# An eight-chunk raw weight ring, and twenty weight sums moved from VectorE to GpSimd

## The diff under test

The ring of raw chunks has eight places instead of four. Its memory comes from the scratch that the compiler keeps for the descriptors of GpSimd's own DMAs, which falls to 1024 bytes. The load of a chunk waits for the chunk eight loads earlier. The sums of the gate and up pairs but the first (ten pairs, twenty sums) are written by GpSimd with the same three additions; a load into a place that such a sum reads waits for the sum as well. The other sums stay on VectorE. `LEAD` and the rings of `w_hi` and `w_lo` stay at four. Four semaphores go, by sharing or by a wait that another one covers.

```diff
 R = 4
+RR = 8
 LEAD = R
+SCRATCH = 1024
...
+POOL_SUMS = [N0[_first] + _c for _first in STEPS if _first[0] in ("gate_a", "gate_b") and _first != ("gate_a", 0)
+             for _c, _step in enumerate(STEPS[_first]) if _step[0] == "A"]
...
-        total = 207 * K1
+        total = 207 * K1 + 16 * K1 - SCRATCH
...
-        raw = new("w_raw", [R, CK, GW])
+        raw = new("w_raw", [RR, CK, GW])
...
-            return LOAD_OF[n] % R, LOAD_OF[n] // R
+            return LOAD_OF[n] % RR, LOAD_OF[n] // RR
...
-                if LOAD_OF[n] >= R:
-                    earlier, used = slot_of(LOADED[LOAD_OF[n] - R])
+                if LOAD_OF[n] >= RR:
+                    earlier, used = slot_of(LOADED[LOAD_OF[n] - RR])
                     sync.wait_ge(w_ready[earlier], START + used + 1)
+                    for a in (LOADED[LOAD_OF[n] - RR], LOADED[LOAD_OF[n] - RR] - 1):
+                        if a in POOL_SUMS:
+                            sync.wait_ge(sem("sum_C"), SUM_OF[a + 2])
...
             root_of("x2")
+            tiles = raw[:, :, :, :].rearrange("p s k n -> p (s k) n")
+            for m in POOL_SUMS:
+                for half in range(2):
+                    r, turn = raw_of(m + half)
+                    pool.wait_ge(raw_full[r], 16 * (turn + 1))
+                w = SUM_OF[m + 2]
+                for kind in "CD":
+                    s, used = slot_of(SUMMED[kind][w - 2])
+                    pool.wait_ge(w_ready[s], START + used + 1)
+                a = 2 * raw_of(m)[0]
+                then(G_.tensor_tensor(w_sums[:, :, 0, :], tiles[:, a:a + 4:3, :], tiles[:, a + 2:a + 3, :].to_broadcast([P, 2, GW]), ALU.add))
+                then(G_.tensor_tensor(w_sums[:, 1, 1, :], w_sums[:, 0, 0, :], tiles[:, a + 3, :], ALU.add))
+                pool.sem_inc(sem("sum_D"), 1)
+                G_.tensor_tensor(w_sums[:, 0, 1, :], w_sums[:, 1, 1, :], tiles[:, a + 1, :], ALU.add).then_inc(sem("sum_C"), 1)
...
-                        if KIND.get(m) == "A":
+                        if KIND.get(m) == "A" and m not in POOL_SUMS:
                             weight_sums(m)
...
-    nc = bacc.Bacc("TRN2", target_bir_lowering=False, num_devices=1)
+    nc = bacc.Bacc("TRN2", target_bir_lowering=False, num_devices=1, dynamic_dma_scratch_size=SCRATCH)
```

More of the change, by code:

```diff
@@ L285, in build @@
         P7, P6, P1, Q5 = [side[i // 2][:, 2 * (i % 2):2 * (i % 2) + 2, :].rearrange("p a b -> p (a b)") for i in range(4)]
-        raw_full = [sem(f"raw_full{s}") for s in range(R)]
+        raw_full = [sem(f"raw_full{s}") for s in range(RR)]
         hi_ready = [sem(f"hi_ready{s}") for s in range(R)]
@@ L724, in _ @@
                     wait_taken(pe, GI["mem_k", 0])
-                    transpose(ktok, side[0], "ck_T_ps")
+                    transpose(ktok, side[0], "k_T_ps")
             held = CG - R
@@ L729, in _ @@
                     wait_taken(pe, GI["mem_q", 0])
-                    transpose(qtok, side[1], "cq_T_ps")
+                    transpose(qtok, side[1], "q_T_ps")
                 if c == 2:
-                    pe.wait_ge(sem("ck_T"), 1)
-                    pe.wait_ge(sem("cq_T"), 1)
+                    pe.wait_ge(sem("k_T"), KG + 1)
+                    pe.wait_ge(sem("q_T"), KG + 1)
                     for tt in range(TT):
@@ L958, in rnn_tail @@
                 if c == 2:
-                    copy(yT[:, :, :], side[0][:, :, :], "yr_T", j + 1, "y_T")
+                    act.wait_ge(sem("yr_T"), j + 1)
+                    nc.scalar.activation(yT[:, :, :], side[0][:, :, :], ACT.Copy)
                     nc.scalar.activation(ysq[:, :, :], side[0][:, :, :], ACT.Square).then_inc(sem("y2"), 1)
@@ L1023, in _ @@
                         act.wait_ge(sem("r_min"), j + 1)
-                        nc.scalar.activation(decay[:, :, :], decay[:, :, :], ACT.Exp).then_inc(sem("r_exp"), 1)
+                        nc.scalar.activation(decay[:, :, :], decay[:, :, :], ACT.Exp)
                         nc.scalar.activation(rgate[:, :, :], rgate[:, :, :], ACT.Abs).then_inc(sem("r_abs"), 1)
@@ L1134, in _ @@
                 if c == 2:
-                    copy(kT[:, :, :], side[0][:, :, :], "ck_T_ps", 1, "ck_T")
+                    copy(kT[:, :, :], side[0][:, :, :], "k_T_ps", KG + 1, "k_T")
             for c in splits(N0["mem_v", 0], CG):
@@ L1140, in _ @@
                 if c == 1:
-                    copy(qT[:, :, :], side[1][:, :, :], "cq_T_ps", 1, "cq_T")
+                    copy(qT[:, :, :], side[1][:, :, :], "q_T_ps", KG + 1, "q_T")
                 if c in (3, 4):
@@ L1357, in rnn_tail @@
                 if c == 3:
-                    dve.wait_ge(sem("y_T"), j + 1)
                     dve.wait_ge(sem("y2"), j + 1)
```

## The program it belongs to

```python
def reference(x, mem, positions, ...):
    h = rmsnorm(x, norm_mix_g)
    x = x + hybrid_mixer(h, positions, ...)      # w_in (2048x14336), rnn_proj, attn_proj, mix_out
    h = rmsnorm(x, norm_xq_g)
    mem_n = rmsnorm(mem, norm_mem_g)
    x = x + memory_cross_attention(h, mem_n, ...)
    h = rmsnorm(x, norm_ffn_g)
    x = x + swiglu(h, w_ffn_gate, w_ffn_up, w_ffn_down)
    return rmsnorm(x, norm_final_g)

def swiglu(h, w_gate, w_up, w_down):
    return (jax.nn.silu(h @ w_gate) * (h @ w_up)) @ w_down
```

## The kernel as it stood

| what | value |
|---|---|
| median of three runs | 1749.66 us (1749.62 to 1750.51) |
| time of the profiled execution, and its span | 1750.71 us, 1748.4 us |
| ACT busy | 982.9 us (56%) |
| POOL busy | 28.8 us (2%), 54 instructions |
| chain that ended last, by engine | PE 96%, DVE 2%, DMA 1%, ACT 1% |
| rounding `w_hi<-w_raw`, 128x1024, on ACT | 612 times, 1025 ns each |
| rest `w_lo<-w_raw,w_hi`, 128x1024, on DVE | 612 times, 1181 ns each |
| DMA | 338.22 MB, mean 193 GB/s |

### One profiled run, no edit

How to read it: one execution, slowest core, us unless ns; L and a number is a source line. 1 busy time by engine, 2 the same in 40 slices (tenths; PEclk the granted TensorE clock), 3 DMA queues, 4 the chain that set the end, 5 groups by cost and what they waited for, 6 DMA issues and landing times.

```text
span 1748.4 us, 20370 instructions
## 1 busy us (share of the span) xinstructions
PE 1736.7 (99%) x7911; PEld 1441.0 (82%) x7911; DVE 1316.6 (75%) x1442; ACT 982.9 (56%) x1222; POOL 28.8 (2%) x54
## 2 busy tenths in 40 slices
PE   9999999999999999999999999999999999999998
PEld 7888888888888888888888888888888888888886
DVE  7677687877575757678765579888888788888786
ACT  6767668554555555555455465555554545555554
POOL 1100000000000000000000000000000000000000
PEclk9999999999999999999999999999999999999999
DMA  8565665666565655556755456566666565666664
GB/s 292 172 204 165 197 200 164 204 195 205 163 208 167 217 169 189 172 167 215 267 190 186 143 167 194 192 194 193 195 201 212 184 206 192 193 192 196 215 201 158
DMA packets 176047, 338.22 MB, mean 193 GB/s; under 512 B 10704, under 2 KB 15312, under 8 KB 175696
## 3 DMA queue, kind: packets, MB, share of 16 engines
q1 hardware_dynamic: 173376, 327.98, 59.2%
q0 software_dynamic: 1296, 5.24, 0.9%
q10 hardware_dynamic: 1280, 3.71, 0.5%
HBM read 334.80 MB, written 2.10 MB: 193 GB/s over the span
## 4 chain that ended last, share of the span: by engine, by line
PE 96%; DVE 2%; DMA 1%; ACT 1%; issue 0%; ACTq 0%; POOLq 0%; POOL 0%; DVEq 0%
PE group L484 28%; PE group L486 28%; PE group L485 28%; PE side L484 2%; PE side L485 2%; PE side L486 2%; PE side L547 2%; DVE w_lo L1250 1%; DMA w_raw<-in_w_ffn_down 0%; PE side L681 0%; PE side L665 0%; DMA x_T_in<-in_x_T 0%; ACT w_hi L856 0%; PE side L619 0%; PE side L618 0%
## 5 line engine op out<-in xcount | busy, mean ns | idle before, releaser
L856 ACT ACTIVATE w_hi<-w_raw 128x1024 fp32r<-128x1024 f32 x612 | 620.3, 1025 | 513.0 <-PE group L486 387.1
L1250 DVE TENSOR_TENSOR w_lo<-w_raw,w_hi 128x1024 fp32r<-128x1024 f32 x612 | 709.0, 1181 | 243.6 <-ACT w_hi L856 236.6
L484 PE MATMUL group<-w_hi,x_hi 128*128 128x512 f32 x1460 | 573.4, 393 | 0.5 <-DVE x_res L1601 0.2
L486 PE MATMUL group<-w_hi,x_lo 128*128 128x512 f32 x1460 | 568.7, 390 | 0.0
L485 PE MATMUL group<-w_lo,x_hi 128*128 128x512 f32 x1460 | 568.2, 389 | 0.0
L484 PEld LDWEIGHTS group<-w_hi,x_hi 128*128 128x128 f32 x1460 | 274.1, 188 | 59.0 <-DVE w_lo L1250 1.9
L486 PEld LDWEIGHTS group<-w_hi,x_lo 128*128 128x128 f32 x1460 | 274.0, 188 | 57.6
L485 PEld LDWEIGHTS group<-w_lo,x_hi 128*128 128x128 f32 x1460 | 274.2, 188 | 55.5
L856 ACT ACTIVATE w_hi<-w_sums 128x1024 fp32r<-128x1024 f32 x94 | 99.6, 1061 | 164.0 <-PE group L486 114.2
L1250 DVE TENSOR_TENSOR w_lo<-w_sums,w_hi 128x1024 fp32r<-128x1024 f32 x94 | 114.4, 1222 | 59.2 <-ACT w_hi L856 59.1
L484 PE MATMUL group<-w_hi,inner_hi 128*128 128x512 f32 x286 | 111.5, 390 | 0.0
(11 more groups left out here) (329 smaller groups left out, 1770.3 us busy)
## 6 DMA issues: line engine op xcount, KB each, us to landing
w_raw<-in_w_in SPq DMA_DIRECT2D x223, 512.0 KB, 4.1
w_raw<-in_w_ffn_gate SPq DMA_DIRECT2D x88, 512.0 KB, 3.9
w_raw<-in_w_ffn_up SPq DMA_DIRECT2D x88, 512.0 KB, 4.5
w_raw<-in_w_ffn_down SPq DMA_DIRECT2D x88, 512.0 KB, 4.8
w_raw<-in_w_rnn_proj SPq DMA_DIRECT2D x32, 512.0 KB, 4.8
w_raw<-in_w_attn_proj SPq DMA_DIRECT2D x32, 512.0 KB, 4.7
w_raw<-in_w_mix_out SPq DMA_DIRECT2D x32, 512.0 KB, 4.0
w_raw<-in_w_xkv SPq DMA_DIRECT2D x16, 512.0 KB, 3.7
```

Source lines behind the costliest of these rows:

```text
L484: nc.tensor.matmul(out, h, whi[:, s, k, :], start=start, stop=False)
L486: return nc.tensor.matmul(out, l, whi[:, s, k, :], start=False, stop=stop)
L856: nc.scalar.activation(whi[:, s, ks], src[:, ks], ACT.Copy).then_inc(hi_ready[s], 1)
L1250: V_.tensor_tensor(wlo[:, s, ks], src[:, ks], whi[:, s, ks].bitcast(F32), ALU.subtract).then_inc(w_ready[s], 1)
```

## Measured

Change in run time: +1.7%.

| | before | after |
|---|---|---|
| median of the runs | 1749.64 us (1748.9 to 1750.51, 4 runs) | 1779.16 us (1778.31 to 1780.15, 4 runs) |
| ratio to before, 95% interval | 1 | 1.0167 [1.0155, 1.0179] |
| span of the profiled execution | 1748.4 us | 1778.0 us |

What follows compares the result with a forecast made beforehand. The prediction took TensorE to bound the kernel, so only 0.8 us of its waits for `w_lo` could go: 1749.66 - 0.8 = 1748.9 us, with a range of 1746.9 to 1751.6 us.

Steps and rivals of the forecast that it cites:

- TensorE bounds these stretches and is full: Gate and up stretches: TensorE is busy 120.00 of 120 us at the full granted clock, 1736.7 us over the span.
- all matmuls stay: Whole kernel: the change leaves every TensorE matmul in place.
- the longer ring and the smaller scratch do not matter: Loads and opening: loads issue four chunks earlier but can't bring first products sooner; smaller scratch slows a few DMAs with long slack.
- VectorE's shorter list of work has nothing to give: Gate and up stretches: VectorE loses 2.6 us twenty times, 52 us, but a full TensorE gains nothing from that.
- the bound that I took, 7.8 us a sum: Gate and up pairs: GpSimd's estimated cost per sum if it were three times slower than VectorE.
- the waits of TensorE for `w_lo`: Whole trace before the change: about 2 us of TensorE waiting for `w_lo`, of which 0.8 us was counted as gain.
- the one that made room from averages: Gate and up pairs: GpSimd has room, busy 15.6 of 43.1 us for two sums even if three times slower.
- the strongest rival: Ten pairs: GpSimd additions hold up VectorE up to 15.6 us, exceeding 43.1 by about 4; about 1790 us; slower's chance 0.08.

## Review

### Why the prediction was wrong

**The main cause.** The prediction gave 1748.9 us, and the changed kernel took 1779.16 us, because TensorE had to wait for VectorE six times, 18.1 us in all, and because its clock was lower for a while behind these waits, 10.6 us. While GpSimd ran an addition on SBUF tiles, VectorE did not get an operation with two inputs in SBUF done, and the other way round. In six of the ten gate and up pairs the second sum falls on four small additions of VectorE (`inner_sums`, for the down product), with the `w_lo` that TensorE needs next behind them. Two of these additions took 2.47 and 1.23 us instead of 0.29 each, together 3.1 us, and TensorE waited 3.0 us six times. The granted clock fell behind each of them in the changed kernel, at the first place to 0.50 (1.2 GHz) for 5 us. With only these six sums on GpSimd the kernel took 1774.76 us; with these six alone back on VectorE, 1750.6 us; before the change, 1749.6 us. That it is the engines and not the data: six sets of additions by GpSimd on tiles that nothing else uses, put into the kernel before, gave 1775.99 us, and six sets of fills 1750.49 us. The longer ring, the smaller scratch and the changed semaphores alone gave 1748.99 us.
The Trainium skill states this rule, on the page "SBUF — State Buffer", section "Who interferes with whom": a VectorE instruction with two SBUF inputs contends with a GpSimd instruction that reads SBUF and not with one that only writes it, and the later one blocks fully. The runs agree: 2.47 us beside an addition, 0.29 us beside a fill, and the blocked instruction ends 0.13 to 0.15 us behind the other. That it is the read of the addition, and nothing else in which it differs from a fill, is what the Trainium skill says; no run separates these.

**What held.** That TensorE bounds these stretches and is full; that all matmuls stay; that the longer ring and the smaller scratch do not matter (with them alone 1748.99 us); that VectorE's shorter list of work has nothing to give. GpSimd's own price was lower than the bound that I took, 7.8 us a sum: 2.39 us for the addition of 128x1024 and 1.39 us for one of 128x512 when it has the way free, against 1.22 and 0.69 us on VectorE. With what it waited for VectorE it was busy for 6.7 us a sum (134.5 us more in all, for twenty sums). The Trainium skill, "GPSIMD Engine Reference", section "3.1 Elementwise — side-by-side cycle accounting", has 1.96 as the ratio of the two engines for a float32 addition of 2048 elements per partition; here, with 1024, 2.39 / 1.22 is 1.96 as well. One reading was off: the waits of TensorE for `w_lo` in the trace of before add up to 1.3 us, and not to about 2 us; the forecast hardly hangs on it.

**The step that failed** is the one that made room from averages: GpSimd busy for at most 15.6 of 43.1 us a pair, VectorE at 86 to 87%, so little can happen. Contention was named as the strongest rival, at 1790 us, and given a chance of 0.08, because by its sum a shared path would have to overfill VectorE's 43.1 us before TensorE felt it. It did not have to. VectorE's other operations grew by 51 us in ten pairs, 5.1 us a pair where the rival had up to 15.6, so that the load of a pair stayed as it was and overfilled nothing; yet TensorE waited. What counts is the slack of the one `w_lo` that comes next. In the kernel before, the `w_lo` of chunk 8 of the pair ran from 1132.08 to 1133.30 and the matmul that takes it began at 1133.35, 0.29 us behind the one ahead of it where 0.23 us is usual: no slack at all, in a stretch where VectorE was idle for 13% of the time.

```profile
1132.08 1.22 DVE L1250 TENSOR_TENSOR w_lo<-w_raw,w_hi 128x1024 fp32r<-128x1024 f32 x1
1133.35 0.50 PE L484 MATMUL group<-w_hi,x_hi 128*128 128x512 f32 x1
```

The trace of before held this, and I read busy shares instead. VectorE worked there without a gap, `w_lo` of the chunk ahead from 1129.88, the four `inner_sums` additions from 1131.03, `w_lo` of chunk 8 from 1132.08, so that time added to one of these last five operations reached TensorE nearly in full: 3.1 us were added, and it waited 3.0 us.

**The size of the rival** was wrong as well. It charged ten pairs with the overflow of their averages, about 40 us. Measured are six places, each with a wait of 3.0 us where there was none before, 18.1 us, and a further 10.6 us by the lower clock, a term that the prediction did not have at all. At the first place the 14 matmul steps behind the wait took 6.09 us (1135.59 to 1141.68) where before they took 3.31 us (1133.35 to 1136.66): the clock added 2.8 us to the 3.0 us of waiting. At the other five it added 1.6 us each. That term is not fixed: with only the six sums on GpSimd the same six waits cost 6.2 us of it, and behind one of them the clock did not fall; why, stays open. The rest of the new idle time is two waits behind `x_res`, 1.8 us instead of 0.2, where the first sum behind the down product's first part met additions to the residual. The other thirteen sums slowed VectorE too, and TensorE had no wait behind them.

**Could it be mended by timing?** In part: with the six sums started one chunk later the kernel took 1763.42 us. The 3.0 us waits became twelve of 0.6 to 0.9 us, since the additions then fell on the `w_lo` of the next two chunks. The move itself gives VectorE nothing here: a sum takes GpSimd about 5.2 us (2.39 + 1.39 + 1.39) against the 2.6 us that VectorE needs for it, so VectorE's two-input work can lose up to twice what it is spared (an estimate from these durations). Measured, 52 us of additions left it and 51 us came back.

### What to carry to other kernels

Moving an addition from VectorE to GpSimd did not free VectorE for other operations that read two SBUF tiles: price it as time in which only one of the two engines does such work, at GpSimd's duration. Before work is put beside a full TensorE, look in the trace for the operand with the least slack (end of `w_lo` against the start of the matmul that takes it) and ask what will run beside it; the average load of the engine does not say. A wait of 3 us of a TensorE that was full mostly also cost 1.3 to 2.8 us of the work behind it, at half the clock (behind 16 of 18 such waits in three runs), while waits of up to 1.3 us did not here.

### What the runs showed that I had not expected

- The exclusion is by instruction and all but complete: a 128x128 addition of 0.29 us took 2.47 us, and two instructions that met ended one behind the other. Fills by GpSimd, 5.56 us of them, did not touch it.
- Operations of VectorE with one input in PSUM passed a running GpSimd addition: in the changed kernel `fold<-fold,group` took 1.21 us at 1113.62 while GpSimd added from 1112.69 to 1114.86. GpSimd was held only by the `w_lo` before it, until 1113.70, and needed 1.16 us from there.
- Twelve waits of 0.6 to 0.9 us, two of them 4 us apart in each place, left the granted clock at 1.00, and so did a wait of 1.28 us in the changed kernel. Behind each of its six of 3.0 us it fell: over 27 us around the place the mean was 0.87 at the first and 0.94 at the other five. With the same six sums alone on GpSimd, and with the six sets of additions on unused tiles, it fell behind five of the six waits of 3.0 us and stayed at 1.00 behind the fifth.
- With eight raw chunks in flight the DMA rate from 20 to 40 us rose from 302 to 372 GB/s, and no engine gained from it.
